# Scores and values by pairs of heads in alternating row halves, four value banks, and a reordered tail of mixing, in a two-layer hybrid decoder step

### What does this kernel compute?

```
xn = RMSNorm(x);  z = xn @ w_in -> q (8 heads x 64), k, v (2 kv heads x 64), u (512), gates (2 x 1024)
A: y = Re(C h) + D*u, h a diagonal complex recurrence over time (32 groups x 64 states);  y = gelu(y)
   ssm = y * sigmoid(y @ w_glu + b_glu)                                # 512 wide
B: s = q k^T / 8 - slope_h * (t - s), 0 <= t - s <= 128, else -inf     # q and k RMS-normed per head
   p = e / (sum(e) + exp(sink_h - m));  attn = p @ v                   # 512 wide
mixed = sigmoid(g_attn) * (attn @ w_attn_o) + sigmoid(g_ssm) * (ssm @ w_ssm_o)
x += mixed @ w_out
x += relu(RMSNorm(x) @ w_up)^2 @ w_down                                # hidden width 4096
```

### What does the change do?

**1. Scores and values by pair.** The unit of work is no longer one head but one half of a pair of heads, with as many columns. Unit u = 2i + part covers both heads of pair i over part of the tiles. Scores alternate between rows 0 to 63 (into bank 2) and rows 64 to 127 (into bank 3). Values of part 0 open both heads' banks, part 1 closes them. Even pairs use banks 4 and 5, odd pairs 6 and 7 (block 0 of layer 0 stays on 4 and 5).

```diff
+def value_bank(l, b, i):
+    return 4 if l == 0 and b == 0 else 4 + 2 * (i % 2)
...
-                Sv = PSUM[:, 2:4, :].rearrange("p a (t c) -> p (a t) c", t=2)
-                keys, qs = KT[rows, 128:640], R2[rows, i, 0:512]
-                for t in range(3):
-                    pe.matmul(Sv[:, t, :], lhsT=keys[:, 128 * t:128 * t + 128], rhs=qs[:, 128 * t:128 * t + 256], start=True, stop=True)
...
+                tiles = ((0, 128, 0, 256), (256, 384, 256, 256)) if part == 0 else ((0, 256, 128, 256), (256, 512, 384, 128), (384, 0, 0, 128))
+                for to, key, q, wd in tiles:
+                    for e in range(2):
+                        rows = slice(64 * e, 64 * e + 64)
+                        mm = pe.matmul(PSUM[:, 2 + e, to:to + wd], lhsT=KT[rows, key:key + 128], rhs=R2[rows, i, q:q + wd], start=True, stop=True)
+                mm.then_inc(s_done, 1)
```

```diff
-                def denominator(h):
-                    i, half = h // 2, h % 2
-                    w.wait_ge(pv_done, 8 * g + h + 1)
...
+                def denominators(i):
+                    w.wait_ge(pv_done, 8 * g + 2 * i + 2)
...
+                    act.activation(out=LD[0:64, :], in_=PSUM[64:128, bank, :], func=AF.Ln, bias=par[64:128, c:c + 1])
+                    act.activation(out=LD[64:128, :], in_=PSUM[0:64, bank + 1, :], func=AF.Ln, bias=par[0:64, c:c + 1]).then_inc(den_ln, 1)
                     w.wait_ge(den_ln, n.up("den"))
-                    act.activation(out=LD, in_=LD, func=AF.Exp, scale=-1.0).then_inc(den_done, 1)
+                    act.activation(out=LD[:, :], in_=LD[:, :], func=AF.Exp, scale=-1.0).then_inc(den_done, 1)
 
                 for h in range(1, 8):
                     exps(h)
-                    denominator(h - 1)
-                    if h == 4 and not first:
+                    if h >= 2 and h % 2 == 0:
+                        denominators(h // 2 - 1)
+                    if h == 1 and not first:
                         states(g, 2)
...
-                for h in range(8):
-                    attn(h)
-                    if h < 6:
-                        mask(h + 2)
-                    filler(h)
+                for i in range(4):
+                    if i < 3:
+                        mask(2 * i + 2)
+                    filler(2 * i)
+                    attn(i)
+                    if i < 3:
+                        mask(2 * i + 3)
+                    filler(2 * i + 1)
```

```diff
                 mixa(3)
-                gelu_head(l, 2)
+                if b == 3:
+                    gelu_head(l, 2)
                 mixa(4)
...
                 mixa(7)
                 if b < 3:
+                    gelu_head(l, 2)
                     gelu_head(l, 3)
```

```diff
-                for kv in range(2):
-                    rows = slice(kv * 64, (kv + 1) * 64)
-                    for sl in range(16):
+                halves = [(kv, slice(kv * 64, (kv + 1) * 64)) for kv in range(2)]
+                for sl in range(16):
+                    for kv, rows in halves:
                         pe.matmul(PSUM[:, 2 + kv, sl:256:16], lhsT=CKT[rows, sl, :], rhs=R2[rows, :, 512 + sl:576:16],
                                   start=True, stop=True)
```

```diff
+def branch_order(b):
+    if b == 3:
+        return [("so", i) for i in range(8)]
+    return [("gs", 6)] + [("so", i) for i in range(7)] + [("gs", 7), ("so", 7)]
...
-                        keep(("so0", "so1", "gs3"))
+                        keep(("gs3", "so0", "so1"))
```

```diff
                 if b == 3:
-                    for i in range(2):
+                    for i in range(4):
                         for d in range(4):
                             sp.dma_start(out=UP[32 * d:32 * d + 32, i::4, 128:144],
                                          in_=u_home(b)[32 * i:32 * i + 32, :, 512 + 16 * d:528 + 16 * d]).then_inc(ups_in, 16)
...
-                if b == 3:
-                    for i in range(2, 4):
-                        for d in range(4):
-                            pool.dma_start(out=UP[32 * d:32 * d + 32, i::4, 128:144],
-                                           in_=u_home(b)[32 * i:32 * i + 32, :, 512 + 16 * d:528 + 16 * d]).then_inc(ups_in2, 16)
```

127 lines of the change are left out of this document (60 added, 67 removed).

### Where does the old version spend its time?

One profiled execution on the slowest core, in us unless ns is written; L12 is line 12 of the kernel. 1 busy time (PEld: TensorE's weight loads), 2 busy tenths in 40 slices (PEclk: granted clock), 3 DMA queues, 4 the chain that ended last, 5 costly groups with the idle time before them and its releaser, 6 DMA issues.

```text
span 1999.4 us, 33565 instructions; the slowest of 8 cores (1990.1 to 1999.4 us)
## 1 busy us (share of the span) xinstructions
PE 1788.9 (89%) x10716; PEld 1012.5 (51%) x10878; DVE 1180.2 (59%) x2256; ACT 743.5 (37%) x1258; POOL 618.8 (31%) x841
## 2 busy tenths in 40 slices
PE   4667898979899999999997889898888999999998
PEld 1532444546655555565554444444565555555554
DVE  6464867756685566734355768595567644443434
ACT  6552646455422211122226455554543111112111
POOL 3002323150333444333331241515123333333332
PEclk9578999998999999999997899999899999999999
DMA  9616844334372354644103343434437121222214
GB/s 237 163 28 136 233 127 120 117 101 122 89 148 43 54 84 65 95 74 75 43 22 85 92 130 106 136 107 120 104 113 125 22 35 30 43 43 43 43 22 174
DMA packets 83463, 187.38 MB, mean 94 GB/s; under 512 B 32608, under 2 KB 35808, under 8 KB 83232
## 3 DMA queue, kind: packets, MB, share of 16 engines
q0 software_dynamic: 43568, 143.85, 32.9%
q1 hardware_dynamic: 39728, 41.40, 7.1%
HBM read 214.17 MB, written 36.73 MB: 125 GB/s over the span
## 4 chain that ended last, share of the span: by engine, by line
PE 73%; DVE 10%; issue 6%; ACT 5%; DMA 2%; POOL 2%; SPq 1%; DVEq 0%; ACTq 0%; POOLq 0%
PE PS L660 64%; PE PS L670 1%; PE PS L696 1%; DVE a_Ma L1425 1%; PE PS L760 1%; ACT a_Xc L1060 1%; ACT a_PT L1195 1%; DVE a_GA L1425 1%; SPq L601 1%; DMA a_UY<-a_UP 1%; PE PS L774 1%; DVE X L1425 1%; POOL a_GA L2088 1%; DVE H L1425 1%; DVE a_Mb L1425 1%
## 5 line engine op out<-in xcount | busy, mean ns | idle before, releaser
L1425 DVE TENSOR_TENSOR X<-X,PS 128x512 f32<-128x512 f32 (+2 forms) x720 | 425.4, 593 | 467.6 <-PE PS L660 456.6
L660 PE MATMUL PS<-XN,wr 128*128 128x512 bf16 (+3 forms) x3485 | 637.9, 337 | 44.1 <-DVE XN L1428 14.4
L660 PEld LDWEIGHTS PS<-XN,wr 128*128 128x128 bf16 x3536 | 347.1, 99 | 289.8 <-issue 55.9
L660 PE MATMUL PS<-b_H,wr 128*128 128x512 bf16 (+1 forms) x2514 | 467.8, 342 | 10.2 <-DVE X L1425 7.7
L2108 POOL TENSOR_TENSOR b_H<-b_R 128x512 bf16<-128x512 bf16 (+1 forms) x320 | 295.1, 923 | 559.7 <-ACT b_R L1362 558.9
L1362 ACT ACTIVATE b_R<-PS 128x512 bf16<-128x512 f32 (+1 forms) x320 | 167.1, 522 | 736.2 <-PE PS L660 727.1
L660 PEld LDWEIGHTS PS<-b_H,wr 128*128 128x128 bf16 x2560 | 247.4, 98 | 220.0 <-issue 10.8
L2023 POOL DMA_DIRECT2D wr<-wab x154 | 82.4, 537 | 493.5 <-PE PS L660 289.3
L660 PE MATMUL PS<-b_XN,wr 128*128 128x512 bf16 x1006 | 223.5, 379 | 0.9
L660 PEld LDWEIGHTS PS<-b_XN,wr 128*128 128x128 bf16 x1024 | 100.1, 98 | 117.2
L660 PE MATMUL PS<-a_GA,wr 128*128 128x512 bf16 (+2 forms) x626 | 124.5, 349 | 4.9 <-DVE a_GA L1425 3.1
(11 more groups left out here) (214 smaller groups left out, 1820.2 us busy)
## 6 DMA issues: line engine op xcount, KB each, us to landing
wr<-wab POOLq DMA_DIRECT2D x154, 512.0 KB, 4.4
wr<-wf POOLq DMA_DIRECT2D x64, 512.0 KB, 6.9
wr<-wa POOLq DMA_DIRECT2D x22, 512.0 KB, 11.1
wab<-wr SPq DMA_DIRECT2D x22, 512.0 KB, 11.6
wab<-wa POOLq DMA_DIRECT2D x22, 512.0 KB, 6.5
yt<-X SPq DMA_DIRECT2D x3, 2048.0 KB, 8.7
X<-xt SPq DMA_DIRECT2D x2, 2048.0 KB, 32.2
X<-xt SPq DMA_DIRECT2D x1, 2304.0 KB, 20.6
```

Of the source, the lines that this page charges most:

```text
L660: mm = pe.matmul(out, lhsT=lh, rhs=rh, start=(i == 0), stop=(i == m))
L1425: return dve.tensor_tensor(out=out, in0=a, in1=b, op=o)
```

### What were the times without the change?

| | |
|---|---|
| median of 3 runs | 2000.06 us |
| profiled execution: its own time | 2000.52 us |
| profiled execution: span of the slowest core | 1999.4 us |
| spans of the 8 cores | 1990.1 to 1999.4 us |
| granted TensorE clock of the cores (share of full) | 0.960 to 0.963 |
| PE busy | 1788.9 us, 89% |
| VectorE busy | 1180.2 us, 59% |
| ScalarE busy | 743.5 us, 37% |
| GpSimd busy | 618.8 us, 31% |

### What was predicted before the run?

The prediction took PE, busy 1788.9 of 1999.4 us, as the bound, with VectorE nearly as full in the attention loop. Terms of -1.8, -0.15, -0.7, +0.4, -9.0, -0.4 and -1 summed to -12.65: 2000.5 to 1987.8 us, range 1977 to 1998.5.

### Did it help?

The kernel now needs 0.6% less time.

The changed kernel takes 1989.09 us (median), the kernel before 1999.39 us on the same chip: a ratio of 0.994, with a 95% interval from 0.9925 to 0.9955. The prediction said 1987.8 us, between 1977.0 and 1998.5. The time lies near it, but as the blocks show, not for the reasons given: two terms were much too small, one was too large, and in most blocks the ninth load (the one that now stands ahead of y's transfers on POOL) cost more than the sum had for it.

What follows compares the result with a forecast made beforehand.

Steps and rivals of the forecast that it cites:

- Attention by pairs: Attention loop: between -1.7 and +1.05 us a block, taken as -0.3 in each of six blocks, -1.8 in all.
- The second bound: Attention loop: VectorE is nearly as full as PE, 24.32 of 26 us against 23.76, so two engines bound it.
- gelu_head's move: Ahead of the u tiles: -0.15 (layer 0 block 1), -0.7 (layer 1 block 1), +0.4 (layer 1 block 0).
- rival 3: Glu: y's transfers wait for the ninth load's landing, 4.4 us in five blocks, 11.1 in one; 2021 us, chance 0.10.
- rival 1: Blocks 0 and 1: u tiles' gains of 1.9 us each come through, another 6 us; 1982 us, chance 0.18.
- The move to SP: Block 2's tail: eight small transfers leave POOL, additions start 4.33 us earlier; -4.5 us a layer, -9.0 in all.
- rival 2: No measurable change: block 2 gives 2.7 us a layer, layer 0's block 0 loses 3; 1995.4 to 1999 us, chance 0.15.
- gs6 ahead of so0: Tail: a gate tile of 1.73 us fills so0's wait of 1.79 us, but nothing reaches the end; 0.
- attn_sample: Value part of the sample tokens, halves in turn: between -1.5 and +1.3 us, taken as -0.2 a layer, -0.4 in all.
- Block 0 of layer 0: First block: ga 3 us earlier, but y's landing may take it back; between -4 and +3 us, taken as -1.
- Rival 5: Attention loop: PE alone sets it, so overlapping halves save up to 0.27 us in 64 units; 1971 us, chance 0.03.
- rival 4: Attention loop: the halves don't overlap, a pair takes 6.2 us instead of 6.0; 1991 us, chance 0.09.

Runs made afterwards that it cites:

- x_den: Changed kernel with denominators of pair i behind the exponentials of unit 2i+3 and attn(i) behind mask(2i+3); no time given, scores(0) to ga 27.1 us against 27.0.
- b_rest: Kernel before with only gelu_head(l, 2) behind mixa(7), the sixteen small transfers on SP and attn_sample's halves in turn; 1974.69 us, ratio 0.9888.
- x_tail: Changed kernel with the old order of the tail's tiles and of loads, so no ninth load ahead of y's transfers; 1980.88 us, ratio 0.9894.
- x_head: Changed kernel with gelu_head(l, 2) back between mixa(3) and mixa(4) in blocks 0 to 2; no time given, blocks 1.6 to 5.6 us longer.
- x_load: Changed kernel with the ninth load behind y's transfers again in blocks 0 to 2; 1978.86 us, ratio 0.989.

### Why was the prediction right or wrong?

**The sum** was -12.65 us; the medians of the cores give -15.9, the timed runs -10.3, with an interval of about -9 to -15. It was right by misses that cancelled: the blocks differ from their terms by up to 4 us each way.

**Attention by pairs** (-0.3 in each of six blocks). The pair's 5.98 us came as worked out. The second bound came too: taking ScalarE's chain out of the path (x_den) brought ga no earlier. Ga came 0.5, 1.3, 0.4 and 2.1 us earlier in blocks 1 and 2, about 0.5 of it in the loop itself and the rest because fewer cores had a first out tile at the lower clock: before, that tile took 3.0 to 3.6 instead of 1.90 us on 12 of 32 (eight cores, four blocks), now on 3. Before, each of the 12 reached ga some 1.6 us later. Block 0 of layer 1, for which I had said "nothing", lost 1.15 us. As a whole the term is not needed, b_rest shows: what x_tail has over it up to ga, it loses behind ga.

**gelu_head's move** ("-0.15, -0.7, +0.4"). In block 1 of layer 0 this came as said: y's transfers start at 290.09 in a block that began 1.6 us earlier (221.5 after, 223.1 before), 0.4 us earlier in it than before, and glu comes 0.8 earlier, 0.5 of it from ga. In the other four blocks the step failed, where I had the load cost at most what the move gave: glu comes 0.3 us later in block 2 of layer 0, 1.5 and 0.6 later in blocks 0 and 1 of layer 1, and 0.3 earlier in block 2. x_head shows what it is worth within this change, 1.6 to 5.6 us a block; b_rest, without the ninth load, has glu 1.9 to 3.8 us earlier in blocks 0 to 2 except one (0.6, block 1 of layer 1, where ga itself came 1.6 later).

**The ninth load.** I had let it take the gain of gelu_head's move and no more, and as rival 3 at 4.4 us a block. It cost 1.2 to 2.8 us a block outside the first (x_load), 6.9 us of the median span and 10 us of the time. That is rival 3's step (y's transfers come later by the load) at 1.8 us a block on average instead of 4.4, and on average below the 2.1 us from which I had it decide. By the rows above the delay is less the load's landing than its wait for PE: POOL starts y's eight transfers 0.58 us after the load, and had waited 2.93 us for PE ahead of it. With the load behind them (x_load) the kernel takes 1978.86 us, rival 1's outcome (1982) and a little more. It is the largest single thing in this change that I didn't put into the sum.

**The move to SP** ("-4.5 in each layer, the issue time plus a little"). Over-sized: from glu on it gave 2.5 and 1.4 us alone, and block 2 as a whole got 2.5 and 1.6 us shorter in the changed kernel, about the 2.7 of rival 2. I had taken the time removed where the room behind it, 3.6 us in layer 0 and 2.2 in layer 1, was smaller. Rows for layer 1 would have told, had I read them.

**gs6 ahead of so0** (0): as forecast (x_tail). **attn_sample** (-0.2 a layer): mis-sized; 2.3 us a layer. I took the middle of a bound where the row of 5.1 us of small matmuls spoke for its end, and I did not see that these 5.1 us were spent almost wholly at the lower clock (0.52 on core 0). **Block 0 of layer 0** (-1): ga came 3.2 us earlier, as said, but y's landing took back none of it (-4.3 at glu); the wait there grew by 0.5 us only. b_rest has -4.0 in this block without any gain at ga; its wait for y is 2.5 us shorter. So most of this gain can be had without the attention's part.

**Rival 5** (PE alone, 17 us) fell: 64 units got 0.21 us shorter, 13 us in all, and no stage shows them; **rival 4** by the 0.33 us for 1024 columns, against 0.43 at the out tile's pace.

### What carries over to other kernels?

Price a removed piece of work by the room until the next bound, read in every stage that repeats, and not by its own length. When an order of tiles is changed, look at what the order of loads does in the queue that issues them: one 512 KB load ahead of eight small transfers, itself waiting for PE, cost 6.9 us of the median span, and the reordering gave nothing. And when a change bundles a large rewrite with three small moves, run the small moves alone: here the three together gave as much as the best version with the rewrite.
